# A layer norm between two matmul phases: the second half's sums taken whole from VectorE's running sums, later in the next phase

## The diff under test

For all norms but the last, the second half's running sums take in chunks 6 and 7 as well, on VectorE, and TensorE sums the half with the four fp32r products alone; the two float32 products go. Those four products move from behind the first part of the second half to `between`, which now comes behind the fifth chunk of `quad` and not the fourth. The conversions to high (ScalarE) and low (VectorE) parts of the second half move from before the first half's to steps 4 and 5 of the normalization. Three products of the second half's part 6 are issued ahead of the first half's sums.

```diff
@@ quad (TensorE)
                         for i in (0, 1, 2):
                             one(i, 0, c)
-                        if c == 3 and between is not None:
-                            between()
                         if c == 4:
                             pe.wait_ge(lo_ready[s], at_ + 1)
                             for k in range(4):
                                 low(3, 0, k)
                         if c >= 4:
                             one(3, 0, c)
+                        if c == 4 and between is not None:
+                            between()
@@ norm_sums, norm_last, second_half, proj_end (TensorE)
-                pe.wait_ge(S["stats_ready"], 2 * n + 2 - h)
+                pe.wait_ge(S["stats_ready"], 2 * n + h + 1)
+                whole = h == 1 and n < 4 * L - 1
                 for i in (0, 1):
                     out = PS[:, 4 + 2 * i + h, 0:TH]
                     mm(out, ONESR[:, :], SUMS_[:, (2 + i) * T + h * TH:(2 + i) * T + (h + 1) * TH], True, False)
-                    mm(out, ONESR[:, :], SUMS_[:, i * T + h * TH:i * T + (h + 1) * TH], False, False)
+                    m = mm(out, ONESR[:, :], SUMS_[:, i * T + h * TH:i * T + (h + 1) * TH], False, whole)
+                    if whole:
+                        m.then_inc(S["st_q"] if i else S["st_s"], 1)
...
                 if h and 4 * l + i < 4 * L - 1:
-                    k = 2 * (4 * l + i)
-                    pe.wait_ge(S["pair_ok"], k + 1)
-                    mm(PS[:, 5, 0:TH], ONES, Y67[:, :], False, True).then_inc(S["st_s"], 1)
-                    pe.wait_ge(S["pair_ok"], k + 2)
-                    mm(PS[:, 7, 0:TH], ONES, SQ[0][:, hs(1)], False, True).then_inc(S["st_q"], 1)
+                    norm_sums(4 * l + i, 1)
                     return
...
-                    if p == 0:
+                    if p == 0 and 4 * l + i == 4 * L - 1:
                         norm_sums(4 * l + i, 1)
...
+                (j, tiles), rest = parts[0], parts[1:]
+                part(l, j, of(1, tiles[:1]))
                 norm_sums(n, 0)
-                second_half(l, n_of[name], parts)
+                second_half(l, n_of[name], [(j, tiles[1:])] + rest)
@@ layer_norm (ScalarE)
+                        if not last and c == 4:
+                            sums_hi(n, 1)
                         if not last and c == 5:
                             means(1)
@@ proj_out (ScalarE)
-                            sums_hi(4 * l + n, 1)
                             square_last(n, 0, 0)
                             sums_hi(4 * l + n, 0)
+                            if 4 * l + n == 4 * L - 1:
+                                sums_hi(4 * l + n, 1)
@@ layer_norm (VectorE), before the steps
-                ve.drain().then_inc(S["sums_ok"], 1)
...
                 ve.wait_ge(S["sums_hi"], 2 * n + 1)
                 settle(ve)
-                sums_lo(1)
-                ve.wait_ge(S["sums_hi"], 2 * n + 2)
-                settle(ve)
                 sums_lo(0)
@@ layer_norm (VectorE), the steps
                     if g == 2:
                         residual_last(1, 0)
+                        ve.drain()
+                        tt(YS[:, hs(1)], YS[:, hs(1)], Yf[:, ch(6, 1)], ALU.add)
                     if g == 3:
                         residual_last(1, 1)
                         ve.drain()
-                        tt(Y67[:, :], Yf[:, ch(6, 1)], Yf[:, ch(7, 1)], ALU.add).then_inc(S["pair_ok"], 1)
+                        tt(YS[:, hs(1)], YS[:, hs(1)], Yf[:, ch(7, 1)], ALU.add)
                     if g == 4:
                         ve.wait_ge(S["sq_last"], split(l, i, 1, 1))
                         settle(ve)
-                        tt(SQ[0][:, hs(1)], SQ[0][:, hs(1)], SQ[1][:, hs(1)], ALU.add).then_inc(S["pair_ok"], 1)
+                        tt(QS[:, hs(1)], QS[:, hs(1)], SQ[0][:, hs(1)], ALU.add)
+                        ve.drain()
+                        tt(QS[:, hs(1)], QS[:, hs(1)], SQ[1][:, hs(1)], ALU.add)
+                        ve.drain().then_inc(S["sums_ok"], 1)
+                    if g == 5:
+                        ve.wait_ge(S["sums_hi"], 2 * n + 2)
+                        settle(ve)
+                        sums_lo(1)
                     if g == 5 and not last:
                         l_, j_ = (l, j1 + 3) if j1 < CHUNKS else (l + 1, 3)
                         s, n_ = chunk_at(l_, j_)
                         ve.wait_ge(hi_ready[s], n_ + 1)
                         settle(ve)
                         tt(WL[s][:, :], WR[s][:, :], WH[s][:, :].bitcast(F32), ALU.subtract).then_inc(lo_ready[s], 1)
                     if g == 6:
                         head(1)
                         ve.drain()
                         sub(*steps[8])
```

More of the change, by code:

```diff
@@ L166, in build @@
         XH = place("XH", KC * T + PAD, F32R)
-        XL0 = at[0]
         XL = place("XL", KC * T + PAD, F32R)
-        Y67 = nc.alloc_sbuf_tensor_at("Y67", [128, TH], F32, offset=XL0 + (7 * T + TH) * 4)
         Yf = place("Y", KC * T)
@@ L326, in build @@
         names = ("const_in small_in x_in0 x_in1 x_in2 x_in3 x_hi x_ready mem_in mem_hi mem_ready "
-                 "group_end h_ready ff_sum ff_hi ff_lo ff_mm ff_part ff_copy y_upd y_sq q_add sums_ok sums_hi stats_ready half_mm y_last sq_last pair_ok st_s st_q st_rd moments var rstd ln_d y_fin "
+                 "group_end h_ready ff_sum ff_hi ff_lo ff_mm ff_part ff_copy y_upd y_sq q_add sums_ok sums_hi stats_ready half_mm y_last sq_last st_s st_q st_rd moments var rstd ln_d y_fin "
                  "caches_in gla_in pooled pool_mm pool_hi pool_lo kr_ready krp_ok krot_mm "
@@ L1384, in sums_hi @@
                 def sums_hi(n, h):
-                    act.wait_ge(S["sums_ok"], 2 * n + 2 - h)
+                    act.wait_ge(S["sums_ok"], 2 * n + h + 1)
                     f(two(SUMS_[:, 2 * T:4 * T])[:, :, hs(h)], two(LN_[:, 0:2 * T])[:, :, hs(h)],
@@ L1840, in layer_norm @@
                 tt(QS[:, hs(0)], QS[:, hs(0)], SQ[m6 % 2][:, hs(0)], ALU.add)
-                ve.drain().then_inc(S["sums_ok"], 1)
+                ve.drain().then_inc(S["sums_ok"], 2 if last else 1)
                 ve.wait_ge(S["sums_hi"], 2 * n + 1)
-                settle(ve)
-                sums_lo(1)
-                ve.wait_ge(S["sums_hi"], 2 * n + 2)
                 settle(ve)
@@ L1857, in layer_norm @@
                         both(h, 0, MEAN, ALU.subtract)
+                        if h == 0:
+                            ve.wait_ge(S["sums_hi"], 2 * n + 2)
+                            settle(ve)
+                            sums_lo(1)
                         ve.wait_ge(S["rstd"], 2 * n + h + 1)
```

## What the kernel has to compute

```
for l in range(2):
    x = layer_norm(ALPHA * x + 0.5 * swiglu(x, w_ffn1_in, w_ffn1_out), g[0], b[0])
    x = layer_norm(ALPHA * x + token_mixing(x) @ w_out,                g[1], b[1])
    x = layer_norm(ALPHA * x + memory_attend(x, k, v, w_q, w_o),       g[2], b[2])
    x = layer_norm(ALPHA * x + 0.5 * swiglu(x, w_ffn2_in, w_ffn2_out), g[3], b[3])

def layer_norm(x, g, b):
    mu = jnp.mean(x, -1, keepdims=True)
    var = jnp.mean(jnp.square(x - mu), -1, keepdims=True)
    return (x - mu) * lax.rsqrt(var + EPS) * g + b
```

## The kernel as it stood

| what | value |
|---|---|
| median of 3 runs (lowest, highest) | 2755.16 us (2754.96, 2755.76) |
| the profiled execution's own time, its span | 2756.9 us, 2755.1 us |
| granted TensorE clock | 0.999 of full speed |
| PE busy | 2727.7 us, 99% |
| DVE busy | 1799.2 us, 65% |
| ACT busy | 1172.5 us, 43% |
| POOL busy | 523.5 us, 19% |
| chain that ended last, PE's share | 94% |

### Profiler output for the unedited kernel

The page is one execution under the profiler, slowest core; times in us unless marked ns, Lnnn a source line. Parts: engine busy times, 40 slices in busy tenths (PEclk is TensorE's granted clock), DMA queues, the critical chain, the costliest instruction groups (busy, mean ns, idle before and its releaser), DMA issues.

```text
span 2755.1 us, 53787 instructions
## 1 busy us (share of the span) xinstructions
PE 2727.7 (99%) x21630; PEld 2637.4 (96%) x21630; DVE 1799.2 (65%) x2824; ACT 1172.5 (43%) x1840; POOL 523.5 (19%) x220
## 2 busy tenths in 40 slices
PE   8999999999999999999999999999999999999998
PEld 8999998799999899999999999987999998999998
DVE  6777666655446478777687776566554364777775
ACT  4344454522345363433454434544223453634344
POOL 0000023134372220000300001331443622100002
PEclk9999999999999999999999999999999999999999
DMA  4333322022362123233233333221233621233232
GB/s 156 103 97 93 100 82 93 24 93 92 94 214 77 44 83 98 89 102 94 88 93 97 95 96 96 82 85 40 85 94 93 214 70 51 83 98 92 93 100 71
DMA packets 75771, 257.94 MB, mean 94 GB/s; under 512 B 10704, under 2 KB 15696, under 8 KB 74256
## 3 DMA queue, kind: packets, MB, share of 16 engines
q1 hardware_dynamic: 68432, 240.66, 28.2%
q10 hardware_dynamic: 7104, 13.94, 1.4%
HBM read 246.70 MB, written 7.87 MB: 92 GB/s over the span
## 4 chain that ended last, share of the span: by engine, by line
PE 94%; DVE 3%; DVEq 1%; issue 1%; ACT 1%; ACTq 0%; DMA 0%; POOL 0%; PEldq 0%
PE PS L490 93%; DVE LNT L1766 1%; PE PS L895 0%; DVE SUMS L1766 0%; DVE O L1769 0%; PE PS L1193 0%; DVE SC L2278 0%; DVEq L2498 0%; DVEq L2290 0%; ACT LNT L1255 0%; DVE P L2298 0%; DVE Y L1769 0%; DMA WR<-in_w 0%; ACTq L1563 0%; DVEq L2087 0%
## 5 line engine op out<-in xcount | busy, mean ns | idle before, releaser
L480 POOL TENSOR_TENSOR WL<-WR,WH 128x1024 fp32r<-128x1024 f32 x216 | 523.3, 2436 | 2192.1 <-ACT WH L1255 2191.8
L490 PE MATMUL PS<-XH,WH 128*128 128x272 f32 x2464 | 596.7, 292 | 7.6 <-DVE XL L1766 7.6
L490 PE MATMUL PS<-XL,WH 128*128 128x272 f32 x2464 | 588.5, 289 | 0.0
L1255 ACT ACTIVATE WH<-WR 128x1024 fp32r<-128x1024 f32 x450 | 464.1, 1051 | 192.7 <-DMA WR<-in_w 161.9
L490 PEld LDWEIGHTS PS<-XH,WH 128*128 128x128 f32 x2464 | 425.8, 189 | 13.0 <-issue 9.6
L490 PEld LDWEIGHTS PS<-XL,WH 128*128 128x128 f32 x2464 | 426.7, 189 | 0.7 <-issue 0.5
L490 PE MATMUL PS<-XH,WL 128*128 128x272 f32 x2464 | 427.1, 289 | 0.2 <-DVE WL L1766 0.2
L1255 ACT ACTIVATE LNT<-PS 128x272 f32<-128x272 f32 (+5 forms) x350 | 153.6, 449 | 576.7 <-PE PS L490 560.9
L490 PEld LDWEIGHTS PS<-XH,WL 128*128 128x128 f32 x2464 | 354.6, 188 | 0.7 <-DVE WL L1766 0.4
L490 PE MATMUL PS<-HH,WH 128*128 128x272 f32 x1408 | 298.5, 289 | 0.0
L490 PE MATMUL PS<-HL,WH 128*128 128x272 f32 x1408 | 297.4, 288 | 0.0
(11 more groups left out here) (273 smaller groups left out, 5015.2 us busy)
## 6 DMA issues: line engine op xcount, KB each, us to landing
WR<-in_w SPq DMA_DIRECT2D x450, 512.0 KB, 3.7
MRAW<-in_mem ACTq DMA_DIRECT2D x2, 1024.0 KB, 4.9
MKs<-in_memk_in ACTq DMA_DIRECT2D x2, 1024.0 KB, 6.2
MVs<-in_memv_in ACTq DMA_DIRECT2D x2, 1024.0 KB, 9.4
out_mem_k<-MKp ACTq DMA_DIRECT2D x2, 1024.0 KB, 6.1
out_mem_v<-MVp ACTq DMA_DIRECT2D x2, 1024.0 KB, 8.6
out_y<-Y SPq DMA_DIRECT2D x3, 544.0 KB, 3.0
Y<-in_x ACTq DMA_DIRECT2D x2, 544.0 KB, 6.8
```

Of the source, the lines that this page charges most:

```text
L480: pool.tensor_tensor(WL[s][:, :], WR[s][:, :], WH[s][:, :].bitcast(F32), ALU.subtract).then_inc(lo_ready[s], 1)
L490: return pe.matmul(out, lhsT, rhs, start=start, stop=stop, skip_group_check=True)
L1255: return act.activation(out, in_, func, **kw)
```

## Timing with the edit

Run time went up by 0.66%.

The changed kernel takes 2773.58 us (median of 4 runs, 2773.24 to 2774.45) against 2755.46 us before (median of 4 runs): a ratio of 1.0066, 95% interval 1.0053 to 1.0078, or 18.1 us slower. TensorE's busy time hardly moved (2727.7 to 2727.2 us) while the span grew by 16.4 us (2755.1 to 2771.5): the loss is waiting. The profiled execution of before, 2756.9 us, lay 1.4 us above its median, so this pair of traces shows a little less than the medians.

The account below looks back on a forecast made before the run. The prediction took TensorE to bound the kernel, with VectorE full up to `head(1)`: 2.65 us later in each of seven norms, 18.5 us slower, nothing given back, the eighth changing little; 2773.5 us, range 2765 to 2780.

Parts of the forecast that it names:

- What the change removes: TensorE: float32 pair (7 x 0.9) and most of the SUMS wait (7 x 0.3) go, about 8.4 us of work.
- The waits: TensorE in `quad`: about 1 us for chunk 3, 0.7 for the weights' low part, 2 for chunk 6's low part.
- The step that was mis-sized: First norm's 2.65 us delay to the half's end taken for seven norms: 7 x 2.65 = 18.5 us slower.
- slack of 0.2 us: Low part of chunk 6, before the change: ended at 394.14, when TensorE wanted it at 394.4.
- The rival: VectorE's chain has more room, chunk 6's low part arrives in time: 2747 us; chance of faster by over 0.2%: 0.06.

Follow-up runs that it names:

- the work alone: The kernel before, with three more VectorE operations of the sizes the change adds, each a tile's maximum with itself; sums' products and places as before: 2765.96 us, ratio 1.0038.
- the late place alone: The kernel before, with the second half's two float32 products issued behind the fifth chunk of `quad`, not the fourth; VectorE's work as before: 2767.19 us, ratio 1.0043.

## Looking back

### Why the prediction was right, and where a size was off

The prediction said 2773.5 us, 18 us slower, and the kernel took 2773.58.

**The main cause.** Between two phases, VectorE's chain to the low part of chunk 6 of the first half runs just ahead of TensorE, and the change lengthens it twice. It puts about 1.7 us more work in it (two additions, a drain, the low part of the sums), and it issues the second half's sums one chunk and the new waits later, so that `head(1)`, which must read them, starts at 393.83 us and not at 391.12 in the first norm. TensorE then stands still at chunk 6: 1.93 us by the profile in the first norm, 1.6 in the other six. With the work alone the kernel took 2765.96 us, 10.6 slower; with the late place alone 2767.19, 11.7 slower. In the changed kernel both are at work, in turn (first norm): VectorE's extra work makes TensorE wait for chunk 3 (0.72) and for the fourth tile's weights (0.38), so the sums go out late, so VectorE waits for the statistics (1.16). With the sums' products put back behind the fourth chunk the last wait was gone and the kernel took 2769.06 us, though TensorE ran one stretch of some 3 us at half its clock in the traced execution, which cost 1.5 us.

**What the change removes.** The prediction counted 0.9 us a norm for the two float32 products and 0.3 for the wait for SUMS, and said that these count for nothing while VectorE is behind. Shown: with the two products left out alone the kernel gained 2.0 us (2753.45, within its interval of nothing), with VectorE's additions for them left out too, 4.5 us (2750.90). The wait for SUMS did go, 2.3 to 0.4 us. The 0.9 us was the right size: the trace of the kernel without the products and their additions has 5.1 us less over the seven norms, and 1.2 us more are still lost at chunk 6, in stops too short for the list of waits.

**The waits.** About 1 us at chunk 3, 0.7 at the weights and 2.0 at chunk 6 were forecast, and `head(1)` at 393.95. Between the starts of products, less the usual 0.125, the trace has 0.88, 0.54 and 2.09 us, and 393.83. (The weights' low part was put at 392.05, where the 1.8 us of added work on 390.15 make 391.95; it ended at 391.79.) The end of the first half was to come 2.65 us later; counted from the first half's sums it is 2.73 later in the first norm.

**The step that was mis-sized.** The prediction took the first norm for all seven: "Seven norms have the same order and much the same times". The order is the same, the times are not. In the first norm before, VectorE stands 0.54 us between the statistics' last operation and the next subtraction; in the other six it is 0.18. The first and the second norm of the kernel before:

```profile
392.48 1.31 DVE L1766 TENSOR_TENSOR Y<-Y,LNT 128x272 f32<-128x272 f32 x3 [0.54 <-issue]
...
868.85 1.31 DVE L1766 TENSOR_TENSOR Y<-Y,LNT 128x272 f32<-128x272 f32 x3 [0.18 <-issue]
```

So chunk 6 had a slack of 0.2 us only in the first norm and near 0.56 in others, and the delays, each from the first half's sums to the second half's first product, are 2.73, 2.39, 2.41, 2.77, 2.40, 2.42 and 2.43: 17.6 us in sum, not 18.5. That the medians differ by 18.1 lies between the two, and executions of one kernel spread over as much as 3.6 us, so the total does not tell them apart; the distances in the trace do. That the forecast lies 0.1 us from the median is therefore in part chance. The fourth norm, at the boundary of the two layers, has a further wait of 0.31 us for chunk 2: VectorE stands idle for 0.60 us there ahead of a subtraction where it is 0.23 in the first norm. With the extra work alone the fourth norm is also 0.36 us longer than its neighbours, by an idle stretch in another place; with the late place alone it is not. The cause of these stops is open.

**The rival.** That VectorE had more room than its records show, with only the removed work counting (2747 us), is refuted by the run with the extra work alone (2765.96 us, 10.6 slower).

**What stays open.** The two causes are not separate shares of the 18.1 us. Their single losses add up to 22.3 us. Less the 8.4 us that the prediction counted for the removed work (6.3 us for the products, which the run without them and their additions bears out, and 2.1 for the wait for SUMS) that makes 13.9, where 18.1 were lost: a plain sum is too low with the removed work given back, and too high without. That the causes act in turn is read from the timelines: in the first norm `head(1)` waits for nothing with the work alone apart from 0.44 us of issue, waits 2.24 us with the place alone, and 1.16 with both.

### What to carry to other kernels

When the busiest engine is 99% busy, its own work is still not the price of everything on it: look at each hand-over for how far ahead the feeding engine is. Here the slack was 0.2 to 0.6 us, so 1.7 us more work on VectorE made the kernel 10.6 us slower over seven norms, while the two products that it replaced are worth 0.9 us a norm. A value that the feeding engine itself needs back (here the statistics) must not be issued later than that engine arrives: letting TensorE stop 1.4 us for the operands at the early place was cheaper (2769.06 us) than the late place, where it did not stop for them (2773.58 us). Such a stop can have a price beyond its length: in one norm of seven it was followed by some 3 us at half the granted clock. A stop shorter than the overlap of the records is in no list of waits, and only the distance between starts shows it. And read the slack at more than one repetition before multiplying.

### What the hardware showed beside

A float32 product with ones costs TensorE far more than its fp32r neighbours: each of the two shows as a pair of records, and the pairs start 0.46 us apart where fp32r products of the same 272 columns start 0.125 apart, 3.7 times as much. The Trainium skill, "FP8 and Floating Point Precision", section "TensorE Precision Notes", says that true FP32 takes four passes through the array; the trace agrees in size.

On VectorE, an operation of 272 columns on two float32 tiles is 0.44 us long by its record. The next operation starts 0.35 us after it without a drain between (384.86 to 385.21 in the first norm before) and 0.53 us after it with one (385.21 to 385.74). So an addition with a drain ahead of it cost 0.53 us, and a sum of VectorE's time is made with this figure and not with the 0.44 of the record.

In the first norm of most of these kernels VectorE lost a further 0.35 us for which the profile names no wait ("issue"), in different places in different kernels: behind `head(1)`'s last operation in one, between its two operations in another, ahead of it in a third. What it is was not found.
